# Convolution of a decoder trunk: order of GpSimd's products and VectorE's sums, and the halo mask as a copy's bias

## The edit

GpSimd makes the products of chunks 1, 3 and 5 only, each once VectorE's product of the same block is done; VectorE makes that of chunk 7. The sum of an odd chunk is taken after the sum of the next block's even chunk (order of the sums: 0, 2, 1, 4, 3, 6, 5, 7). GpSimd's product with the halo mask is gone: the copy of the first pointwise product out of PSUM becomes an Identity activation with a bias, which is -1e30 for gates of tokens that are not real and 0 elsewhere, so that the sigmoid gives 0.

```diff
+SUMMED = (0, 2, 1, 4, 3, 6, 5, 7)
-POOL_CHUNKS = (1, 3, 5, 7)
+POOL_CHUNKS = (1, 3, 5)
...
-        def conv_gained(pool, c):
-            pool.wait_ge(S("conv_out"), c + 1)
+        def conv_gained(pool, at):
+            c = SUMMED[at]
+            pool.wait_ge(S("conv_out"), at + 1)
...
-                    for c in range(KC):
-                        if c % 2 == 0:
-                            pool.wait_ge(S("sig"), c + 2)
-                            sig = conv_sig[:, c:c + 2, :]
-                            pool.tensor_tensor(sig, sig, halo.unsqueeze(1).broadcast_to([P, 2, WIN]), ALU.mult).then_inc(S("sig_masked"), 1)
-                        if c in POOL_CHUNKS:
-                            pool.wait_ge(S("gated"), c // 2 + 1)
-                            if c >= 4:
-                                pool.wait_ge(S("conv_out"), c - 3)
-                            conv_products(pool, c).then_inc(S("conv_mul"), 1)
-                        if c >= 2:
-                            conv_gained(pool, c - 2)
-                    for c in range(KC - 2, KC):
-                        conv_gained(pool, c)
+                    for k, c in enumerate(POOL_CHUNKS):
+                        pool.wait_ge(S("even_mul"), k + 1)
+                        if c >= 4:
+                            pool.wait_ge(S("conv_out"), SUMMED.index(c - 4) + 1)
+                        conv_products(pool, c).then_inc(S("conv_mul"), 1)
+                        if k:
+                            for at in (2 * k - 2, 2 * k - 1):
+                                conv_gained(pool, at)
+                    for at in range(2 * len(POOL_CHUNKS) - 2, KC):
+                        conv_gained(pool, at)
...
+            if name == "pw1":
+                act.activation(block_out[:, blk % 2, 0:width], bank[4 + blk % 2][:, 0:width], ACT.Identity,
+                               bias=halo, scale=tok_r[:, norm:norm + 1]).then_inc(S("block_copied"), 1)
+                return
...
-            for c in range(KC):
-                act.wait_ge(S("conv_out"), c + 1)
+            for at, c in enumerate(SUMMED):
+                act.wait_ge(S("conv_out"), at + 1)
...
-                dve.wait_ge(S("sig_masked"), b + 1)
+                dve.wait_ge(S("sig"), 2 * b + 2)
...
-            def convolve(c):
+            def summed(c):
                 if c in POOL_CHUNKS:
                     dve.wait_ge(S("conv_mul"), POOL_CHUNKS.index(c) + 1)
-                else:
-                    dve.wait_ge(S("gated"), c // 2 + 1)
-                    chain(conv_products(dve, c))
                 dve.tensor_reduce(conv_acc[:, c, :], conv_tile(c), AX.X, ALU.add).then_inc(S("conv_out"), 1)
             for b in range(4):
                 glu(b)
-                convolve(2 * b)
-                convolve(2 * b + 1)
+                chain(conv_products(dve, 2 * b))
+                dve.sem_inc(S("even_mul"), 1)
+                summed(2 * b)
+                if b:
+                    summed(2 * b - 1)
+            chain(conv_products(dve, 7))
+            summed(7)
```

More of the change, by code:

```diff
@@ L87 @@
 CONSTS = [("conv_cols", 5 * KC), ("lat_gain", QCH + KVCH), ("col_gain", 2), ("gm_bias", 4 * SLOT),
-          ("halo", WIN), ("set_mask", 2 * SETS), ("group_sel", 2 * GROUPS), ("tok_mask", 4 + 2), ("v_gain", 4),
+          ("halo", 1), ("set_mask", 2 * SETS), ("group_sel", 2 * GROUPS), ("tok_mask", 4 + 2), ("v_gain", 4),
           ("rope_gain", 2 * ROPE), ("ident3", STACK), ("stack_sel", 2 * PARTS * STACK), ("causal", SEQ), ("gm_causal", NBLK * SLOT), ("taps", KC * TAPS)]
@@ L799, in _ @@
                 pe.wait_ge(S("conv_sq"), c + 1)
-                a = pe.matmul(bank[3][:, 0:OWN], ones[:, :], conv_sq[:, c, :], start=c == 0, stop=c == KC - 1)
+                a = pe.matmul(bank[3][:, 0:OWN], ones[:, :], conv_sq[:, SUMMED[c], :], start=c == 0, stop=c == KC - 1)
                 if c in WARM_BEHIND:
@@ L1352, in glu @@
                 dve.wait_ge(S("block_taken"), blk + 1)
-                dve.sem_inc(S("gated"), 1)
-            def convolve(c):
+            def summed(c):
                 if c in POOL_CHUNKS:
                     dve.wait_ge(S("conv_mul"), POOL_CHUNKS.index(c) + 1)
-                else:
-                    dve.wait_ge(S("gated"), c // 2 + 1)
-                    chain(conv_products(dve, c))
                 dve.tensor_reduce(conv_acc[:, c, :], conv_tile(c), AX.X, ALU.add).then_inc(S("conv_out"), 1)
@@ L1436 @@
         c["gm_bias"] = _np.broadcast_to(bias, (4, 2, GD, SLOT)).transpose(1, 2, 0, 3).reshape(P, 4 * SLOT)
-        c["halo"] = _np.broadcast_to(real.astype(f32), (P, WIN))
+        gate_slot = _np.concatenate([_np.ones(SLOT, bool), real, _np.ones(SLOT - WIN, bool)])
+        c["halo"] = _np.where(gate_slot, 0.0, NEG)[:, None]
         part = _np.arange(P)
```

## The computation

```python
def conformer_conv(h, w_pw1, b_pw1, w_dw, b_dw, norm_gain, w_pw2, b_pw2):
    z = h @ w_pw1 + b_pw1
    a, g = jnp.split(z, 2, axis=-1)
    z = a * jax.nn.sigmoid(g)
    z = lax.conv_general_dilated(z, w_dw[:, None, :], window_strides=(1,),
                                 padding=[(CONV_WIDTH - 1, 0)],          # 31 taps, causal
                                 feature_group_count=CONV_CH) + b_dw     # 1024 channels
    z = jax.nn.silu(rms_norm(z, norm_gain))
    return z @ w_pw2 + b_pw2
```

## The kernel as it stood

| | us |
|---|---|
| time, median of 3 runs | 478.96 (478.62 to 479.51) |
| the profiled execution: its span, which is its own time | 482.2 |
| spans of the eight cores in it | 467.3 to 482.2 |
| PE busy in it | 342.5 (71%) |
| DVE busy in it | 243.2 (50%) |
| ACT busy in it | 135.6 (28%) |
| POOL busy in it | 125.8 (26%) |

### Profiler output for the unedited kernel

How to read it: one execution, slowest core, us unless ns; L and a number is a source line. 1 busy time by engine, 2 the same in 40 slices (tenths; PEclk the granted TensorE clock), 3 DMA queues, 4 the chain that set the end, 5 groups by cost and what they waited for, 6 DMA issues and landing times.

```text
span 482.2 us, 4908 instructions; the slowest of 8 cores (467.3 to 482.2 us)
## 1 busy us (share of the span) xinstructions
PE 342.5 (71%) x1669; PEld 116.6 (24%) x1669; DVE 243.2 (50%) x606; ACT 135.6 (28%) x356; POOL 125.8 (26%) x184
## 2 busy tenths in 40 slices
PE   4999978856974487648767775696883472866664
PEld 3443433533110111111111111254641211111110
DVE  3613472677543854394535334349617268643343
ACT  3132561573221322123211111233232433311111
POOL 3203000052442133313432220037401541432300
PEclk8899999979789688756977679589586556665555
DMA  7999977989999999999999999699681899999993
GB/s 198 323 337 331 330 241 226 313 288 311 345 343 310 340 344 332 304 345 334 334 301 351 334 336 304 226 303 348 261 304 46 296 306 334 349 338 342 338 351 147
DMA packets 27018, 146.40 MB, mean 304 GB/s; under 512 B 3184, under 2 KB 3312, under 8 KB 14704
## 3 DMA queue, kind: packets, MB, share of 16 engines
q0 software_dynamic: 13600, 98.57, 61.0%
q1 hardware_dynamic: 13392, 47.50, 30.2%
HBM read 145.93 MB, written 0.13 MB: 303 GB/s over the span
## 4 chain that ended last, share of the span: by engine, by line
DMA 34%; PE 33%; DVE 19%; ACT 7%; issue 4%; POOL 1%; SPq 0%; DVEq 0%; POOLq 0%; ACTq 0%
DMA sb_arena<-uv,sb_idx 32%; PE wide L498 8%; PE bank L602 8%; DVE sb_junk L1153 5%; PE wide L593 3%; PE bank L655 2%; DVE sb_arena L344 2%; DMA sb_ring<-w_in 2%; PE bank L657 1%; PE bank L672 1%; DVE sb_arena L1362 1%; ACT sb_wv L919 1%; PE wide L672 1%; PE bank L476 1%; PE wide L676 1%
## 5 line engine op out<-in xcount | busy, mean ns | idle before, releaser
L1153 DVE SCALAR_TENSOR_TENSOR sb_junk<-wide,sb_arena 128x1024 bf16<-128x1024 f32 x96 | 117.5, 1224 | 135.5 <-DMA sb_arena<-uv,sb_idx 98.6
L602 PE MATMUL bank<-sb_arena,sb_wv 128*64 128x512 f32 (+1 forms) x512 | 122.0, 689 | 69.7 <-ACT sb_wv L919 68.8
L455 POOL DMA_INDIRECT sb_arena<-uv,sb_idx x96 | 93.0, 969 | 253.5 <-PE bank L602 164.0
L593 PE MATMUL wide<-sb_stack,sb_sel 96*128 96x512 bf16 x192 | 77.7, 498 | 6.4 <-issue 6.4
L914 ACT ACTIVATE sb_acts<-sb_dots 128x1 f32<-128x1 f32 x96 | 19.5, 203 | 187.0 <-DVE sb_junk L1153 186.7
L602 PEld LDWEIGHTS bank<-sb_arena,sb_wv 128*64 128x64 f32 (+1 forms) x512 | 21.6, 149 | 135.8 <-ACT sb_wv L919 131.4
L498 PE MATMUL wide<-sb_ring,sb_h_win 128*64 128x256 f32 (+1 forms) x384 | 43.7, 433 | 5.1 <-DVE sb_h_win L1050 2.7
L593 PEld LDWEIGHTS wide<-sb_stack,sb_sel 96*128 96x128 bf16 x192 | 12.5, 106 | 92.9 <-issue 77.7
L919 ACT ACTIVATE sb_wv<-sb_gate_w,sb_acts 128x64 f32<-128x64 f32 (+1 forms) x96 | 32.6, 340 | 3.2
L498 PEld LDWEIGHTS wide<-sb_ring,sb_h_win 128*64 128x64 f32 (+1 forms) x384 | 23.3, 143 | 19.9 <-issue 4.6
L574 PE MATMUL bank<-sb_consts,sb_scratch 128*128 128x16 f32 x12 | 3.3, 355 | 29.4 <-DVE sb_scratch L1134 29.4
(11 more groups left out here) (238 smaller groups left out, 356.1 us busy)
## 6 DMA issues: line engine op xcount, KB each, us to landing
sb_ring<-w_q SPq DMA_DIRECT2D x32, 512.0 KB, 10.3
sb_ring<-pw SPq DMA_DIRECT2D x24, 512.0 KB, 10.8
sb_ring<-w_in SPq DMA_DIRECT2D x8, 512.0 KB, 19.4
sb_ring<-w_out SPq DMA_DIRECT2D x8, 512.0 KB, 19.9
sb_ring<-w_in SPq DMA_DIRECT2D x8, 336.0 KB, 9.7
sb_keys<-keys SPq DMA_DIRECT2D x2, 1024.0 KB, 16.6
sb_arena<-uv,sb_idx POOLq DMA_INDIRECT x96, 19.4
sb_arena<-xT SPq DMA_DIRECT2D x2, 640.0 KB, 7.4
```

Source lines behind the costliest of these rows:

```text
L455: pool.indirect_dma_start(uv[n % UV][0:r, :], None, t[f"uv{layer}"], bass.IndirectOffsetOnAxis(ap=idx[0:r, sg, q:q + 1], axis=0)).then_inc ...
L593: a = pe.matmul(wide[n % 2][:, cols], sel[layer][:, col * P:(col + 1) * P], stack[which][:, cols], start=True, stop=True)
L602: a = pe.matmul(bank[0][tile * slots:(tile + 1) * slots, 0:width], wv[:, n % WV, 0:slots], uv[n % UV][:, D + width * tile:D + width * (til ...
L1153: dve.scalar_tensor_tensor(out=junk[:, :], in0=wide[n % 2][:, :], scalar=1.0, in1=uv[n % UV][:, 0:D], op0=ALU.mult, op1=ALU.mult, accum_ou ...
```

## Timing with the edit

New time over old: 0.9935, so faster.

The changed kernel took 478.08 us (median of 13 runs) against 480.03 for the kernel before (median of 13 runs beside it); the ratio is 0.9935, with a 95% interval of 0.991 to 0.996. That is 3.1 us faster (1.9 to 4.3); of the 478.96 us of before it makes 475.8. Some executions of a kernel are slow ones: all ratios here leave them out, so that this one is not the quotient of the two medians, and the profiled execution of "late sums, start together" is one of them, so that only VectorE's stretch is read from it. The profiled execution has a span of 477.6 us, its slowest core is now core 1.

The account below looks back on a forecast made before the run. The prediction took VectorE's chain of waits in the convolution, 320.8 to 343.9 us, as the bound, not TensorE. Savings of 6.8 and 0.5 less 2.3 added gave 5.0 us, so 474.0 us, range 472.0 to 477.2.

Parts of the forecast that it names:

- VectorE loses the turn in three of four blocks, 2.0 us each: Convolution products: VectorE's slowed beside GpSimd's in three blocks; removing 3 x 2.0, plus 0.8 waiting in the fourth, saves 6.8 us.
- The price of a turn: Convolution blocks: 2.0 us for each one VectorE loses, 0.8 us waiting for GpSimd's product where it does not.
- 2.3 us of added cost: Convolution on VectorE: chunk 7's product 1.2, second block's gates 0.3, two meetings with GpSimd 0.4 each, set against 7.3 saved.
- the product of chunk 7: Convolution's last block: this product moves to VectorE and adds 1.2 us.
- the wait for the second block's gates: Convolution's second block: VectorE waits 0.3 us for gates that end at 323.6 us.
- where VectorE's second product met GpSimd's first: Early convolution: VectorE's second product overlaps GpSimd's first, now started late, and costs some 0.4 us.
- Where a small GpSimd operation met VectorE's last product: End of the convolution: small GpSimd operations meeting VectorE's last products cost perhaps 0.4 us.
- The filler between the last squares: TensorE's filler matmuls behind the last sum: at half clock give back about 1 us (gain 4); at full clock gain 6.
- The next query weights land by 346.5, before they are used at about 349, and the gathers simply shift: Behind the convolution: weights arrive before their use, so they add no wait, and the gathers only move earlier.
- The way to the other side: Copy with a bias: ScalarE table reloads, 2.6 us in each of four blocks, time about 482; slower had chance 0.06.

Follow-up runs that it names:

- late sums, start together: The changed kernel, chunk 7's product on VectorE included, but GpSimd's products start together with VectorE's of the same block; ratio 1.0009 (0.9963 to 1.0054) to the kernel before.

## Looking back

### Why the prediction was right, and where its sum was not

The forecast was 5.0 us less, to 474.0 in a range of 472.0 to 477.2, and faster with a chance of 0.91. The kernel became 3.1 us faster (ratio 0.9935, 0.991 to 0.996). The main cause is the one named. Before, VectorE and GpSimd started their products of a block together, and one of the two had to let the other go first (it lost the turn); VectorE also needed GpSimd's product within the same block. Now GpSimd's product of an odd chunk (2.15 us) starts behind VectorE's, runs beside VectorE's sums and is asked for a block later. So the stretch from the first gates to the last sum, which VectorE sets, fell from 22.1 us in the mean of the eight cores to 17.9. In that stretch the two halves of the change work only together: with the late start alone, sums in place, it was 20.6, with the late sums but both engines starting together it was 22.0 and the whole kernel as slow as before (ratio 1.0009, 0.9963 to 1.0054), and with the mask as a bias alone it was 21.4 (ratio 0.9993).

Point by point:

- *"VectorE loses the turn in three of four blocks, 2.0 us each"*: this is the step that failed in size. It was true of the profiled core, and of one more. Five of the eight cores lost only one turn of four and one lost two (21.5 us from gates to last sum, 22.5, and 23.6 on the two unlucky ones). The change took 3.6 us off the five and 5.7 off the two, 4.2 in the mean. The slowest core's page stood for all.
- The price of a turn was right for what the change does. A block took 6.04 us where VectorE lost the turn, 4.93 where it won and then waited 0.8 for GpSimd's product, and takes 4.06 now: 2.0 and 0.9 less. What the sum did not say is that the turn itself is only 0.9 of the 2.0. The rest is a wait that stands in its place as long as the product is needed in the same block: with the late start alone VectorE waited 1.0 in each block, and a block took 5.13. With all eight products on VectorE the stretch was 21.15, less than the 22.1 with GpSimd's help.
- Of the 2.3 us of added cost the product of chunk 7 (1.18) was right. The rest was put too high: the wait for the second block's gates was 0.2 and not 0.3, and where VectorE's second product met GpSimd's first it lost 0.1, not 0.4. Where a small GpSimd operation met VectorE's last product it was GpSimd's that waited (1.24 us instead of 0.37), and VectorE lost nothing of the 0.4. So on the profiled core's pattern the last sum came 5.7 us sooner, where 5.0 was forecast. This error went the other way from that of the turns and hid part of it.
- The filler between the last squares was to take back 1 us or give 1. In the mean it did neither: the second pointwise product starts 3.46 us behind the last sum, 3.40 before. Before it started 4.5 and 4.6 us behind on the two cores with the longest stretch and 2.9 to 3.2 on the others. After it is 2.9 on three cores, with the last four pieces of filler in 1.11 us, and 3.8 on five, with a part of it at half clock. With two of the filler matmuls gone it was 3.55.
- *"The next query weights land by 346.5, before they are used at about 349, and the gathers simply shift"*: the gathers did, 111.8 us after and 111.7 before. The weights did not. What had landed on the profiled core (the last of it at 347.2) was the first eight of 16 pieces; the ninth, which TensorE multiplies before it turns the first queries, was asked for only behind the start of the second pointwise product, and in the changed kernel it stands behind a full queue. The stretch from the second pointwise product to the first queries grew from 10.87 to 11.50 us in the mean, and TensorE's waits for weights in it from 0.4 to 1.0; on the slowest core TensorE waited 3.8 us for weights in all, 1.5 of it for the ninth piece. With 0.875 MB of keys less in the queue the stretch was 10.54. The next step, to the indices, took 0.2 more.
- The sum as measured: 4.2 for the products and sums, less 0.1, less 0.6 and 0.2 for the weights, 3.35 by the marks of two executions, 3.1 by the clock.
- The way to the other side, a table reload for the copy with a bias, did not come. The copy took 0.57 us where it had taken 0.47, with no more table loads than before.

What stays open: the kernel with the late start and the sums in place was 0.9% faster than before (0.991, 0.9874 to 0.9947), where its marks explain 0.3%. Its interval overlaps the changed kernel's, and the two were timed beside different runs of the kernel before (medians 487.10 and 480.03), so these runs do not rank the two by the clock. By the marks they lie 1.7 us apart. That both halves are needed is thus shown for the stretch, and not for the time of the whole kernel.

### What to carry to other kernels

When two engines contend with each other, do not count the contended time as the prize for ending the contention: ask what the waiting engine would do next, for it may wait for the other's result anyhow. Here starting the helper later took 0.8 us off the stretch, and 3.5 together with asking for its result later. Read the same stretch on every core before taking durations from the slowest one, as a race that falls either way can fall differently there. And when a compute stretch ahead of a full transfer queue is shortened, look at how much idle time that queue has: of the 4.2 us won here 0.8 went to waits for weights that did not come sooner.

### What the runs showed of the hardware

- Two products with two SBUF inputs each, on VectorE and GpSimd, take turns. In every pair whose records start within 10 ns of each other, one takes its usual time (1.19 us on VectorE, 2.15 on GpSimd) and the other 3.2 us, nearly the sum of both. A sum on VectorE, with one input, takes 1.19 us beside a GpSimd product as it does alone. The Trainium skill, in "SBUF — State Buffer", section "Who interferes with whom", states that a VectorE instruction with two SBUF inputs contends with a GpSimd instruction that reads SBUF. It also states that tensor_reduce on trn2 never contends. The traces agree with both, by the 3.2 and the 1.19 us.
- The record's start does not tell who wins. In the 32 pairs of the kernel before GpSimd's record never starts after VectorE's; VectorE still won 19 of them. On all eight cores VectorE lost the first block's turn and won the second's; with the late sums and a common start it lost the first two on all eight.
- Also a small GpSimd operation (128x32, 0.37 us) takes 1.23 to 1.33 us when it meets a VectorE product.
- TensorE's filler matmuls take 0.24 us a piece (8 in 1.89) on some cores and twice that (8 in 3.76) on others of the same execution (that with less filler). In the windows of before, core 3, the granted clock is 1.00 (2.4 GHz) until about 337 us, where TensorE had run no matmul since 334.2, and then 0.50 (1.2 GHz) until about 347.
